# A fused decoder trunk on one core: the gate's narrow columns in four column groups at the entry of the second block, and a changed order of loads and emptyings there

## The chip, the cores and the metric

The kernel runs on one core of a Trainium2 chip. The metric is the device time of one execution in microseconds (us); less is better. Besides the times of several runs there is one profiled execution, from which all rows below are taken. The engines are TensorE (PE; its weight loads are PEld), VectorE (DVE), ScalarE (ACT), GpSimd (POOL) and SyncE (SP, which here only issues DMAs). An entry like DVEq or SPq is the sequencer or DMA queue of that engine.

## The reference

One inference step of a trunk of two layers, for a prompt of 1024 tokens and 8 samples of 8 tokens, 1088 columns in all (`T`), model width 1024. Layer 0 mixes with HGRN2 and differential attention, layer 1 with RWKV-7; each mixer is followed by a squared-ReLU MLP, each sub-layer is wrapped in a layer norm, and after the MLP comes a gated input embedding (`ple`). The part that matters here is the head of layer 1's mixer:

```python
x_prev = jnp.concatenate([shift0[:, None, :], x[:, :-1]], axis=1)
xx = x_prev - x
xr, xw, xk, xv, xa, xg = (x + xx * mix[m] for m in range(6))
r = xr @ rw_w_r          # 1024 x 1024 each
k = xk @ rw_w_k
v = xv @ rw_w_v
w = ... jnp.tanh(xw @ rw_w1) @ rw_w2 ...      # rw_w1: 1024 x 64
a = sigmoid(rw_a0 + (xa @ rw_a1) @ rw_a2)     # rw_a1: 1024 x 64
g = sigmoid(xg @ rw_g1) @ rw_g2               # rw_g1: 1024 x 160
```

## The kernel before

**Layout.** Activations stand feature-major: a tile of 128 partitions by 8 blocks (`KT`) of 1088 columns. A projection runs over the 8 blocks of its input and cuts the 1088 columns into three (`CUTS`: 364, 364, 360), one PSUM bank each; two sets of three banks (banks 0 to 2, and 3 to 5) are used in turn, and `job_free` tells when a set has been emptied. The order of each engine's work is written out by hand, with semaphores between engines; an engine does its instructions in that order, so an instruction that waits holds all behind it.

**Weights.** SP loads weights by 1024 columns into a ring of two slots (`load_unit`, L358), when `w_used` says the slot is free. For the large projections a weight and an input are each split into a high and a low part: ScalarE makes the high part (`split_w`, L893), VectorE the low part and frees the slot (`split_w`, L1393); the inputs go the same way (L1017 high, L1613 low). `dense` (L2141) then takes, for each block, nine matmuls: high by high, high by low, low by high, over three cuts.

**The entry of the second block.** After the last `ple` output VectorE makes, for each block k, the shifted difference and a mix (`mix`, L1590): first 8 for the gate (xg), then 16 for decay and rate (xw and xa in turn), then for r, k and v 8 each, where every mix is followed by the subtraction of the block before it (`low`, L1611).

- SP waits until all of `ple` is done (`ple_ct`, L426), then loads the gate's first 128 columns into a slot, its last 32 columns into `lora2`, and rw_w1 and rw_a1 into the other slot; the 32 columns and rw_a1 signal the same semaphore `g2_land`.
- TensorE waits for both (L2297) and runs the gate block by block (`hidden_in`, L2278): three matmuls with 128 weights, three with 32. Then a small transpose, then decay and rate in the same way, with 64 weights each. Then r, k and v: each 8 outputs by `dense`; during the last output each block frees its input (`read`, semaphore `xm_used`), so that VectorE can begin the next projection's mixes.
- ScalarE applies the gate's sigmoids (`hidden_out`, L986 and L987), stores the shift rows, and then, for each of r, k and v, splits the first weight, makes the 8 high parts of the input, and goes through the outputs: `split_w` of output t, `evacuate` (L996: copy out of PSUM, free the banks, store to a scratch tensor in DRAM) of output t - 1. The last output is emptied before the next projection begins. Tanh and copy of decay and rate (`hidden_out` 2 and 3) stand before the eighth block of r.

Of the kernel before, what the change touches and what calls it, by code (L numbers as in the profile page):

```python
# [132 lines left out]
def trunk_program(nc, a, o):  # L133

    with ExitStack() as ctx:
        def sb(name, cols, dt=F32, rows=P):
            return ctx.enter_context(nc.sbuf_tensor(name, [rows, cols], dt))
# [19 lines left out]
        par = sb("par", 256)  # L157
        causal = sb("causal", P)
        newmask = sb("newmask", 64)
        cst = sb("cst", 16)  # L160
# [20 lines left out]
        def carve(start, sizes, of=None):  # L181
# [61 lines left out]
        job_free = [sem(f"job_free{q}") for q in range(2)]  # L243
        (in_rows, in_x, in_misc, consts, par_tr, par_ok, xt_done, xt_copied, lam_ok,
         in_evac, hg_pre, hg_exp, hg_ready, gram_done, gram_used, kdt_done, kdt_ok, vm_ok, u_done,
         states_ok, s0_land, o_done, o_sq, ss_done, rinv_ok, hg_done, hg_stored,
         ko_done, ko_ok, kv_stored, qp_ok, qk_done, nmax_ok, probs_ok, w_ok, wtr_done, wt_ok, pv_done,
         ktr_done, kta_ok, ktd_ok, sqk_done, s_nmax, s_probs, s_comb, swt_done, swt_ok, attn_done, kv_used) = (sem(n) for n in (
            "in_rows in_x in_misc consts par_tr par_ok xt_done xt_copied lam_ok "
            "in_evac hg_pre hg_exp hg_ready gram_done gram_used kdt_done kdt_ok vm_ok u_done "  # L250
# [13 lines left out]
        rkv_st = [sem(f"rkv_st{n}") for n in range(4)]  # L264
        (sg_ok, sg_tr, sg_rows, shift_stored, xm_ok, xm_used, lora_ok, rw_masks, rkv_land, lora2_land, g2_land, ws_land,
         rw_mm, rw_dve, rw_act, rw_tr, rw_trc, gr_done, gr_used, pool_made, akv_done, tb_ok,
# [3 lines left out]
            sem(n) for n in (  # L270
            "sg_ok sg_tr sg_rows shift_stored xm_ok xm_used lora_ok rw_masks rkv_land lora2_land g2_land ws_land "
            "rw_mm rw_dve rw_act rw_tr rw_trc gr_done gr_used pool_made akv_done tb_ok "
# [79 lines left out]
        def _(sp):  # L352
# [72 lines left out]
            load_mlp(0)  # L425
            sp.wait_ge(ple_ct, 2 + KT)  # L426
            load_unit("lora", 0, 0, a["rw_g1"][0][:, 0:P])
# [5 lines left out]
            sp.dma_start(both[:, :, 0:64], a["rw_w1"][0].rearrange("(k p) c -> p k c", p=P)).then_inc(w_land[slot], 16)  # L433
            sp.dma_start(both[:, :, 64:P], a["rw_a1"][0].rearrange("(k p) c -> p k c", p=P)).then_inc(g2_land, 16)
            for name in "rkv":
# [58 lines left out]
        def _(pool):  # L494
# [87 lines left out]
            def norm(n):  # L582

                sq = squares[n % 2]
                for c, (lo, cols) in enumerate(CUTS):
                    for m in (0, 4):
                        pool.wait_ge(ln_sq, 4 * (3 * n + c) + (2 if m == 0 else 4))
                        pool.tensor_tensor(sq[:, m:m + 2, lo:lo + cols], sq[:, m:m + 2, lo:lo + cols],  # L588
                                           sq[:, m + 2:m + 4, lo:lo + cols], ALU.add)
                        pool.drain().then_inc(ln_sqsum, 1)  # L590

            norm(0)
            norm(1)
            pool.wait_ge(ple_ct, 2 + KT)
# [93 lines left out]
        def _(act):  # L688
# [20 lines left out]
            for k in range(KT):  # L709
                act.wait_ge(xt_done, k + 1)  # L710
                f(xs(xa, k), pset(k % 2), ACT.Copy).then_inc(xt_copied, 1)
            act.wait_ge(par_tr, 1)
            f(par[:, 0:112], bank(6, 112), ACT.Copy)
            f(par[:, P:P + 126], bank(6, 126, P), ACT.Copy)
            act.drain().then_inc(par_ok, 1)

# [269 lines left out]
            hidden_out(0, hid_g1, (0, P), ACT.Sigmoid)  # L986
            hidden_out(1, hid_g2[0:32, :], (0, 32), ACT.Sigmoid)  # L987
            act.wait_ge(sg_tr, 1)
# [7 lines left out]
            def evacuate(m, name, i, j):  # L996
# [4 lines left out]
                for src, lo, n in pieces(q):  # L1001
# [4 lines left out]
                              rows4[j]).then_inc(rkv_st[j], 16)  # L1006

            for m, name in enumerate("rkv"):
                split_w(name, 0, 0, ahead=m == 0)
                for k in range(KT):  # L1010
                    if m == 0 and k == KT - 1:
                        hidden_out(2, hid_wa[0:64, :], (0, 64), ACT.Tanh)
                        hidden_out(3, hid_wa[64:P, :], (64, P), ACT.Copy)
                        act.drain().then_inc(lora_ok, 1)
                        act.wait_ge(shift_stored, 32)
                    act.wait_ge(xm_ok, (3 + m) * KT + k + 1)
                    f(xs(r_hi, k), xs(mixed[1], k), ACT.Copy).then_inc(xhi_ok, 1)  # L1017
                for t in range(KT):
                    if t:
                        split_w(name, t // 4, t % 4)  # L1020
                        evacuate(m, name, (t - 1) // 4, (t - 1) % 4)
                evacuate(m, name, 1, 3)

# [163 lines left out]
        def _(v):  # L1187
# [11 lines left out]
            v.tensor_reduce(small[:, 19:20], lamv[:, 128:192], AX.X, ALU.add)  # L1199
            v.wait_ge(par_ok, 1)  # L1200
            lb = par[:, 250:254]
# [388 lines left out]
            def mix(n, k, m):  # L1590

                at = 64 + m * 8 + k
                v.scalar_tensor_tensor(out=xs(mixed[n], k), in0=xs(xa, k), scalar=par[:, at:at + 1],  # L1593
                                       in1=xs(lo8, k), op0=ALU.mult, op1=ALU.add).then_inc(xm_ok, 1)
# [10 lines left out]
            v.drain().then_inc(sg_ok, 1)  # L1605
            for k in range(KT):
                mix(1, k, 1)
                v.wait_ge(xm_used, k + 1)
                mix(0, k, 4)
            for n, m in enumerate((0, 2, 3)):  # L1610
# [224 lines left out]
        def _(pe):  # L1835
# [21 lines left out]
            pe.transpose(bank(6, 112), prow[0:112, 0:P], ident[0:112, 0:112])  # L1857
            pe.transpose(bank(6, 126, P), prow[0:126, P:2 * P], ident[0:126, 0:126]).then_inc(par_tr, 1)
            pe.wait_ge(xt_copied, KT)
# [436 lines left out]
            pe.wait_ge(w_land[slots[0][0]], slots[0][1] * 16 + 16)  # L2296
            pe.wait_ge(g2_land, 32)  # L2297
            for k in range(KT):
                hidden_in(k, k + 1, ((0, 0, P, ring, slots[0][0] * 1024, P, 0), (1, 0, 32, lora2, 0, 32, 0)))
            pe.drain().then_inc(w_used[slots[0][0]], 1)  # L2300
            pe.wait_ge(sg_ok, 1)
            pe.transpose(bank(7, P, 0, 0, 72), rows4[3][:, 0:72], ident[:, :]).then_inc(sg_tr, 1)
            for q in range(2):
                pe.wait_ge(job_free[q], job("lora", 0, 2 + q)[1] + 1)
            pe.wait_ge(w_land[slots[1][0]], slots[1][1] * 16 + 16)
            pe.wait_ge(sg_rows, 1)
            for k in range(KT):
                hidden_in(k, 8 + 2 * k + 2, ((0, 0, 64, ring, slots[1][0] * 1024, P, 1),
                                             (1, 64, P, ring, slots[1][0] * 1024 + 64, P, 0)))
            pe.drain().then_inc(w_used[slots[1][0]], 1)  # L2310
# [133 lines left out]
            def gate(p):  # L2444

                pe.wait_ge(g2_land, p * 32 + 64)
                for lo, n in SPANS:
                    mm(bank(5, n, lo), lora2[:, P:2 * P], hid_g1[:, lo:lo + n], True, False)
                    last = mm(bank(5, n, lo), lora2[0:32, 2 * P:3 * P], hid_g2[0:32, lo:lo + n], False, True)
                last.then_inc(gn_mm, 1)  # L2450
# [320 lines left out]
```

## Time and profile before

| | |
|---|---|
| median of 3 runs | 4170.25 us (4162.85 to 4170.65) |
| profiled execution | 4169.27 us |
| its span | 4167.8 us |
| mean granted clock of TensorE | 0.959 of full speed |
| TensorE busy | 3814.4 us (92%) |
| VectorE busy | 1651.2 us (40%) |
| ScalarE busy | 1165.9 us (28%) |
| GpSimd busy | 322.6 us (8%) |

The span runs from the first to the last instruction of the profiled execution; its own time is 1.47 us longer. Nearly all matmuls have the line L1837 (the helper `mm`), nearly all activations L703, and plain VectorE operations on two tensors L1189, so a group of instructions is told by its tiles and shapes: `big<-big,lora 128*32` is the gate's 32 columns. A plain fp32 matmul appears as two records, one of the split projections as one. In a timeline, the last bracket is the idle time of the engine before that row and what ended it. The ends of matmuls are modelled, so neighbouring rows may overlap a little.

### The profile page before, as it was taken

To read this page: it belongs to the slowest core of one execution; us is meant where nothing else is said; L and a number is where in the kernel's file an instruction comes from. 1 tells how busy PE (TensorE), PEld (TensorE's weight loads), DVE (VectorE), ACT (ScalarE), POOL (GpSimd) and SP (SyncE) were. 2 spreads that over 40 slices of the span, in tenths; PEclk is the share of its full clock that TensorE was granted. 3 is DMA by queue.
4 is the path that set the end of the run, shared out by engine and by line. 5 is a ranking of instruction groups with operands and counts; after the bars stand their busy time and mean duration, and the time that the engine had idled before them with its cause. 6 is when DMAs were issued, how large, how long until landed. Compare 5 with 4: busy or idle time off the path is not lost.

```text
span 4167.8 us, 83248 instructions
## 1 busy us (share of the span) xinstructions
PE 3814.4 (92%) x35967; PEld 3367.8 (81%) x35967; DVE 1651.2 (40%) x2287; ACT 1165.9 (28%) x1702; POOL 322.6 (8%) x486
## 2 busy tenths in 40 slices
PE   7989797969999999999899888888879999999988
PEld 5656564759899999989688776666658999999988
DVE  3444343534523232363622254555535423222362
ACT  3132323231312021231222244554432312121241
POOL 2111102020000000010400011111101000000010
PEclk9999899989999999999999898999989999999999
DMA  2222212031111111101122111000001111111101
GB/s 86 78 62 69 70 57 82 19 92 49 31 46 41 46 46 41 57 23 39 53 84 79 68 36 35 27 26 29 26 28 38 39 44 46 45 46 42 57 26 69
DMA packets 312444, 205.94 MB, mean 49 GB/s; under 512 B 26280, under 2 KB 298334, under 8 KB 312094
## 3 DMA queue, kind: packets, MB, share of 16 engines
q1 hardware_dynamic: 298416, 165.32, 13.5%
q0 software_dynamic: 9152, 21.77, 1.8%
q10 hardware_dynamic: 4526, 13.66, 0.8%
q8 instruction: 283, 4.64, 0.5%
q14 instruction: 67, 0.55, 0.0%
HBM read 173.66 MB, written 27.04 MB: 48 GB/s over the span
## 4 chain that ended last, share of the span: by engine, by line
PE 76%; DVE 8%; issue 6%; ACT 3%; SPq 2%; DVEq 1%; ACTq 1%; POOLq 1%; PEld 1%; DMA 0%; PEldq 0%; POOL 0%
PE ps L1837 75%; ACT big L703 2%; SPq L344 1%; DVE xa L1464 1%; SPq L328 1%; ACT ring L703 1%; DVE big L1593 1%; ACTq L810 1%; DVE big L1363 1%; DVE h_hi L1189 1%; DVE ring L1189 1%; DVE small L1339 1%; DVE big L1189 1%; PEld ps L1837 1%; DVEq L1341 0%
## 5 line engine op out<-in xcount | busy, mean ns | idle before, releaser
L1837 PE MATMUL ps<-h_hi,wparts 128*128 128x364 f32 (+1 forms) x4800 | 984.5, 331 | 10.2 <-DVE h_lo L1189 9.1
L1837 PEld LDWEIGHTS ps<-h_hi,wparts 128*128 128x128 f32 x4800 | 826.5, 189 | 13.4 <-issue 12.3
L1837 PE MATMUL ps<-x_lo,wparts 128*128 128x364 f32 (+1 forms) x3264 | 680.7, 332 | 37.3 <-DVE h_hi L1189 29.2
L1837 PEld LDWEIGHTS ps<-x_lo,wparts 128*128 128x128 f32 x3264 | 564.8, 190 | 42.4 <-issue 28.3
L1837 PE MATMUL ps<-x_hi,wparts 128*128 128x364 f32 (+1 forms) x2880 | 559.0, 329 | 1.5 <-ACT accum L703 1.5
L1837 PEld LDWEIGHTS ps<-x_hi,wparts 128*128 128x128 f32 x2880 | 489.8, 188 | 2.1 <-ACT accum L703 2.1
L703 ACT ACTIVATE big<-ps 128x512 f32<-128x512 f32 (+10 forms) x334 | 199.6, 621 | 956.1 <-PE ps L1837 501.7
L1837 PE MATMUL ps<-h_lo,wparts 128*128 128x364 f32 (+1 forms) x2016 | 461.0, 329 | 0.0
L703 ACT ACTIVATE wparts<-ring 128x1024 fp32r<-128x1024 f32 x192 | 192.1, 1002 | 843.0 <-PE ps L1837 822.0
L1837 PE MATMUL ps<-big 64*64 64x64 f32 (+6 forms) x7192 | 320.2, 264 | 74.7 <-DMA big<-in_cache_v 26.7
L1837 PEld LDWEIGHTS ps<-big 64*64 64x64 f32 (+3 forms) x7192 | 252.0, 144 | 147.6 <-issue 78.2
L1837 PEld LDWEIGHTS ps<-h_lo,wparts 128*128 128x128 f32 x2016 | 352.5, 188 | 0.8 <-issue 0.2
L1189 DVE TENSOR_TENSOR wparts<-ring,wparts 128x1024 fp32r<-128x1024 f32 x192 | 222.4, 1158 | 320.3 <-ACT wparts L703 304.5
L1837 PE MATMUL ps<-xa,ring 128*128 128x512 f32 (+3 forms) x960 | 337.0, 493 | 7.0 <-POOLq L564 3.4
L1837 PEld LDWEIGHTS ps<-xa,ring 128*128 128x128 f32 x960 | 163.0, 193 | 132.5 <-issue 98.9
L1189 DVE TENSOR_TENSOR accum<-accum 128x1088 f32<-128x1088 f32 x64 | 82.7, 1293 | 434.7 <-ACTq L942 434.4
L1837 PEld LDWEIGHTS ps<-ring 64*64 64x64 f32 x6016 | 170.1, 149 | 82.6 <-DVE ring L1189 35.6
L1837 PE MATMUL ps<-ring 64*64 64x64 f32 (+1 forms) x6016 | 192.4, 245 | 48.2 <-DVE ring L1189 19.8
L1189 DVE TENSOR_TENSOR big<-big 128x64 f32<-128x64 f32 (+7 forms) x354 | 198.7, 591 | 41.8 <-DMA big<-in_da_lam_k 18.3
L703 ACT ACTIVATE accum<-ps 128x728 f32<-128x728 f32 (+1 forms) x128 | 73.1, 624 | 466.3 <-PE ps L1837 465.3
L588 POOL TENSOR_TENSOR big<-big 128x728 f32<-128x728 f32 (+1 forms) x24 | 44.7, 1861 | 1854.5 <-ACT big L703 1847.0
L1189 DVE TENSOR_TENSOR big<-ps,big 128x512 f32<-128x512 f32 (+4 forms) x140 | 96.2, 720 | 214.1 <-PE ps L1837 106.2
(248 smaller groups left out, 3706.0 us busy)
## 6 DMA issues: line engine op xcount, KB each, us to landing
ring<-in_mlp_up SPq DMA_DIRECT2D x64, 512.0 KB, 4.0
ring<-in_mlp_down SPq DMA_DIRECT2D x64, 512.0 KB, 3.7
ring<-in_w_in_even SPq DMA_DIRECT2D x28, 512.0 KB, 7.0
rkv_scratch<-big ACTq DMA_DIRECT2D x24, 544.0 KB, 2.7
big<-rkv_scratch SPq DMA_DIRECT2D x24, 544.0 KB, 5.0
big<-in_cache_k SPq DMA_DIRECT2D x160, 64.0 KB, 1.9
big<-in_cache_v SPq DMA_DIRECT2D x160, 64.0 KB, 1.9
ring<-in_ple_gate SPq DMA_DIRECT2D x16, 512.0 KB, 3.6
```

The lines of the kernel that those rows point to most:

```text
L328: return [eng.value_load(pages[0:1, b * PAGES + g:b * PAGES + g + 1], min_val=0, max_val=a["cache_k"].shape[1] - 1) for g in mine]
L344: eng.dma_start(kv_slot(n)[:, g * P:(g + 1) * P], cache[bass.ds(page, 1), :, bass.ds(i, 1), :].rearrange("a p b d -> p (a b d)")).then_inc ...
L588: pool.tensor_tensor(sq[:, m:m + 2, lo:lo + cols], sq[:, m:m + 2, lo:lo + cols], sq[:, m + 2:m + 4, lo:lo + cols], ALU.add)
L703: return act.activation(out, in_, func, **kw)
L810: act.drain().then_inc(probs_ok, 1)
L1189: return v.tensor_tensor(out, x, y, op)
L1339: v.tensor_reduce(small[:, 24:25], bank(3, n), AX.X, ALU.max)
L1363: v.scalar_tensor_tensor(out=e["P1"][:, 0:n], in0=e["P0"][:, 0:n], scalar=small[:, 34:35], in1=e["P1"][:, 0:n], op0=ALU.mult, op1=ALU.add)
L1464: v.scalar_tensor_tensor(out=xs(xa, k, lo, cols), in0=xs(src, k, lo, cols), scalar=par[:, g + k:g + k + 1], in1=accum[:, lo:lo + cols], op ...
L1593: v.scalar_tensor_tensor(out=xs(mixed[n], k), in0=xs(xa, k), scalar=par[:, at:at + 1], in1=xs(lo8, k), op0=ALU.mult, op1=ALU.add).then_inc ...
L1837: return pe.matmul(out, lhsT, rhs, start=start, stop=stop, skip_group_check=True)
```

## The change

The 32 columns of the gate are no longer multiplied block by block. After blocks 3 and 7, TensorE takes the four blocks at once, block j in column group j (output partitions 32 j to 32 j + 31), so that four partial sums stand on the 128 partitions. ScalarE copies them out unchanged; a matmul with a stack of four 32 x 32 identities (`stack4`, built by GpSimd in the tile `causal`, which is no longer needed then) adds them after block 3 of decay and rate, and ScalarE then applies the sigmoid. SP no longer waits for `ple_ct`; rw_a1 gets a semaphore of its own, `a1_land`. VectorE runs its decay mixes two ahead of its rate mixes, since `xm_used` now comes in fours. The tanh and copy of decay and rate move from before block 7 of r to before block 1. The emptying of the last output of r and of k moves to before block 5 of the next projection's high parts. Two start-up semaphores (`par_tr`, `par_ok`) are merged into others.

```diff
@@ sync
             load_mlp(0)
-            sp.wait_ge(ple_ct, 2 + KT)
             load_unit("lora", 0, 0, a["rw_g1"][0][:, 0:P])
...
-            sp.dma_start(both[:, :, 64:P], a["rw_a1"][0]...).then_inc(g2_land, 16)
+            sp.dma_start(both[:, :, 64:P], a["rw_a1"][0]...).then_inc(a1_land, 16)
@@ gpsimd
             norm(0)
+            pool.tensor_tensor(stack4, ident[:, 0:32], ident[:, 32:64], ALU.add)
+            for m in (2, 3):
+                pool.drain()
+                pool.tensor_tensor(stack4, stack4, ident[:, 32 * m:32 * m + 32], ALU.add)
             norm(1)
@@ scalar
             hidden_out(0, hid_g1, (0, P), ACT.Sigmoid)
-            hidden_out(1, hid_g2[0:32, :], (0, 32), ACT.Sigmoid)
+            hidden_out(1, hid_g2, (0, P), ACT.Copy)
...
+            act.wait_ge(rest_mm, 1)
+            f(hid_g2[0:32, 0:1024], bank(6, 1024, 0, 0, 32), ACT.Sigmoid)
+            f(hid_g2[0:32, 1024:T], bank(5, TS, 360, 0, 32), ACT.Sigmoid)
             for m, name in enumerate("rkv"):
                 split_w(name, 0, 0, ahead=m == 0)
                 for k in range(KT):
-                    if m == 0 and k == KT - 1:
+                    if m == 0 and k == 1:
                         hidden_out(2, hid_wa[0:64, :], (0, 64), ACT.Tanh)
                         hidden_out(3, hid_wa[64:P, :], (64, P), ACT.Copy)
                         act.drain().then_inc(lora_ok, 1)
+                    if m == 0 and k == KT - 1:
                         act.wait_ge(shift_stored, 32)
+                    if m and k == 5:
+                        evacuate(m - 1, "rkv"[m - 1], 1, 3)
                     act.wait_ge(xm_ok, (3 + m) * KT + k + 1)
                     f(xs(r_hi, k), xs(mixed[1], k), ACT.Copy).then_inc(xhi_ok, 1)
                 for t in range(KT):
                     if t:
                         split_w(name, t // 4, t % 4)
                         evacuate(m, name, (t - 1) // 4, (t - 1) % 4)
-                evacuate(m, name, 1, 3)
+            evacuate(2, "v", 1, 3)
@@ vector
-            for k in range(KT):
-                mix(1, k, 1)
-                v.wait_ge(xm_used, k + 1)
-                mix(0, k, 4)
+            for k in range(KT + 2):
+                if k < KT:
+                    mix(1, k, 1)
+                if k >= 2:
+                    v.wait_ge(xm_used, k - 1)
+                    mix(0, k - 2, 4)
@@ tensor
-            pe.wait_ge(g2_land, 32)
+            pe.wait_ge(g2_land, 16)
             for k in range(KT):
-                hidden_in(k, k + 1, ((0, 0, P, ring, slots[0][0] * 1024, P, 0), (1, 0, 32, lora2, 0, 32, 0)))
+                pe.wait_ge(xm_ok, k + 1)
+                for b, (lo, cols) in enumerate(CUTS):
+                    at = slots[0][0] * 1024 + k * P
+                    last = mm(bank(b, cols), ring[:, at:at + P], xs(mixed[0], k, lo, cols), k == 0, k == KT - 1)
+                if k == KT - 1:
+                    last.then_inc(job_done, 1)
+                if k % 4 == 3:
+                    for b, (lo, cols) in enumerate(CUTS):
+                        for j in range(4):
+                            at = (k - 3 + j) * 32
+                            last = mm(bank(3 + b, cols, 0, 32 * j, 32 * j + 32), lora2[:, at:at + 32],
+                                      xs(mixed[0], k - 3 + j, lo, cols), k == 3, k == KT - 1)
+                    if k == KT - 1:
+                        last.then_inc(job_done, 1)
+                    pe.drain().then_inc(xm_used, 4)
...
             pe.wait_ge(w_land[slots[1][0]], slots[1][1] * 16 + 16)
+            pe.wait_ge(a1_land, 16)
             pe.wait_ge(sg_rows, 1)
             for k in range(KT):
-                hidden_in(k, 8 + 2 * k + 2, ((0, 0, 64, ring, slots[1][0] * 1024, P, 1),
-                                             (1, 64, P, ring, slots[1][0] * 1024 + 64, P, 0)))
+                hidden_in(k, KT + (4 + 2 * k if k < 6 else 9 + k), ((0, 0, 64, ring, slots[1][0] * 1024, P, 1),
+                                                                    (1, 64, P, ring, slots[1][0] * 1024 + 64, P, 0)))
+                if k == 3:
+                    for out, lo, cols in ((bank(6, 512, 0, 0, 32), 0, 512), (bank(7, 512, 0, 0, 32), 512, 512),
+                                          (bank(5, TS, 360, 0, 32), 1024, TS)):
+                        last = mm(out, stack4, hid_g2[:, lo:lo + cols])
+                    last.then_inc(rest_mm, 1)
@@ tensor, gate(p)
-                pe.wait_ge(g2_land, p * 32 + 64)
+                pe.wait_ge(g2_land, p * 32 + 48)
```

## Rows read from the trace of the kernel before

**Rows 1.** The page: busy time of each engine, and the chain's shares.

```profile
PE 3814.4 (92%) x35967; PEld 3367.8 (81%) x35967; DVE 1651.2 (40%) x2287; ACT 1165.9 (28%) x1702; POOL 322.6 (8%) x486
...
PE 76%; DVE 8%; issue 6%; ACT 3%; SPq 2%; DVEq 1%; ACTq 1%; POOLq 1%; PEld 1%; DMA 0%; PEldq 0%; POOL 0%
```

**Rows 2.** Timeline of TensorE, 1987 to 2044: start, us, what, [idle before <-releaser].

```profile
1987.13 3.46 PE L1837 MATMUL ps<-big,ring 128*128 128x364 f32 x6 [10.46 <-DMA ring<-in_rw_a]
1990.52 2.02 PE L1837 MATMUL ps<-big,lora 128*32 128x364 f32 x6
...
2021.93 15.48 PE L1837 MATMUL ps<-big,ring 128*64 128x364 f32 x96 [1.03 <-ACTq L990]
2043.57 1.27 PE L1837 MATMUL ps<-x_lo,wparts 128*128 128x364 f32 x3 [6.17 <-ACT big L703]
```

**Rows 3.** Windows: length, busy PE, PEld, DVE, ACT, POOL, PEclk, DMA share, GB/s.

```profile
1987.13:2020.40 33.27, 33.20 (x96) 13.82 (x96) 32.71 (x29) 1.16 (x3) 27.61 (x43) 0.96 0.00 0
2057.80:2141.80 84.00, 84.00 (x504) 83.69 (x503) 8.70 (x7) 14.34 (x20) 0.00 (x0) 1.00 0.24 85
2141.80:2148.62 6.82, 0.00 (x0) 0.03 (x1) 3.92 (x4) 4.30 (x5) 0.00 (x0) 0.88 0.41 145
2148.62:2166.60 17.98, 15.60 (x74) 14.41 (x75) 17.05 (x14) 7.62 (x7) 0.00 (x0) 0.86 0.02 7
```

**Rows 4.** Timeline of VectorE from the gate's first mix to r's subtractions.

```profile
1981.90 1.35 DVE L1593 SCALAR_TENSOR_TENSOR big<-xa,par,big 128x1088 f32<-128x1088 f32 x1
...
2000.22 1.35 DVE L1593 SCALAR_TENSOR_TENSOR big<-xa,par,big 128x1088 f32<-128x1088 f32 x1
...
2001.92 20.29 DVE L1593 SCALAR_TENSOR_TENSOR big<-xa,par,big 128x1088 f32<-128x1088 f32 x16
2024.65 1.35 DVE L1593 SCALAR_TENSOR_TENSOR big<-xa,par,big 128x1088 f32<-128x1088 f32 x1 [2.44 <-PE ps L1837]
...
2031.43 1.28 DVE L1189 TENSOR_TENSOR h_hi<-big,x_lo 128x1088 fp32r<-128x1088 f32 x1
...
2043.75 1.28 DVE L1189 TENSOR_TENSOR h_hi<-big,x_lo 128x1088 fp32r<-128x1088 f32 x1
```

**Rows 5.** Timelines of VectorE (the last `ple` weight) and SP (the last entry load).

```profile
1964.68 0.42 DVE L1189 TENSOR_TENSOR wparts<-ring,wparts 128x256 fp32r<-128x256 f32 x1
...
1981.98 1.48 SPq L434 DMA_DIRECT2D ring<-in_rw_a  x1
```

**Rows 6.** Timeline of TensorE in the sample attention of the first head.

```profile
460.23 1.92 PE L1837 MATMUL ps<-big 128*32 128x512 f32 x16
```

**Rows 7.** Groups by shape, TensorE, 420 to 560: out<-in, count, busy us, mean ns.

```profile
L1837 PE MATMUL ps<-xa,ring 128*128 128x512 f32 x76 | 37.8, 621 | 0.3 <-issue 0.3
```

**Rows 8.** Timeline of ScalarE: end of the gate; decay and rate.

```profile
2020.38 1.28 ACT L703 ACTIVATE big<-ps 32x728 f32<-32x728 f32 x3 [0.81 <-PE ps L1837]
...
2042.41 2.26 ACT L703 ACTIVATE big<-ps 64x728 f32<-64x728 f32 x4
```

**Rows 9.** Timelines of ScalarE, VectorE, TensorE from r to k; k to v.

```profile
2131.04 0.34 ACTq L1005 DMA_DIRECT2D rkv_scratch<-big  x1
2141.83 1.14 ACT L703 ACTIVATE big<-ps 128x728 f32<-128x728 f32 x2 [10.86 <-PE ps L1837]
...
2143.48 1.06 ACT L703 ACTIVATE wparts<-ring 128x1024 fp32r<-128x1024 f32 x1 [0.51 <-issue]
...
2131.34 1.35 DVE L1593 SCALAR_TENSOR_TENSOR big<-xa,par,big 128x1088 f32<-128x1088 f32 x1 [9.54 <-PE ps L1837]
2144.57 1.23 DVE L1189 TENSOR_TENSOR wparts<-ring,wparts 128x1024 fp32r<-128x1024 f32 x1 [11.88 <-ACT wparts L703]
...
2161.98 2.55 DVE L1189 TENSOR_TENSOR h_hi<-big,x_lo 128x1088 fp32r<-128x1088 f32 x2
...
2163.32 0.77 PE L1837 MATMUL ps<-x_lo,wparts 128*128 128x364 f32 x3 [0.71 <-DVE h_hi L1189]
...
2253.35 1.22 DVE L1189 TENSOR_TENSOR wparts<-ring,wparts 128x1024 fp32r<-128x1024 f32 x1 [11.88 <-ACT wparts L703]
```

More of the change, by code:

```diff
@@ L158, in trunk_program @@
         causal = sb("causal", P)
+        stack4 = causal[:, 0:32]
         newmask = sb("newmask", 64)
@@ L243, in trunk_program @@
         job_free = [sem(f"job_free{q}") for q in range(2)]
-        (in_rows, in_x, in_misc, consts, par_tr, par_ok, xt_done, xt_copied, lam_ok,
+        (in_rows, in_x, in_misc, consts, xt_done, xt_copied, lam_ok,
          in_evac, hg_pre, hg_exp, hg_ready, gram_done, gram_used, kdt_done, kdt_ok, vm_ok, u_done,
@@ L248, in trunk_program @@
          ktr_done, kta_ok, ktd_ok, sqk_done, s_nmax, s_probs, s_comb, swt_done, swt_ok, attn_done, kv_used) = (sem(n) for n in (
-            "in_rows in_x in_misc consts par_tr par_ok xt_done xt_copied lam_ok "
+            "in_rows in_x in_misc consts xt_done xt_copied lam_ok "
             "in_evac hg_pre hg_exp hg_ready gram_done gram_used kdt_done kdt_ok vm_ok u_done "
@@ L264, in trunk_program @@
         rkv_st = [sem(f"rkv_st{n}") for n in range(4)]
[L265 removed]
+        (sg_ok, sg_tr, sg_rows, a1_land, rest_mm, shift_stored, xm_ok, xm_used, lora_ok, rw_masks, rkv_land, lora2_land, g2_land, ws_land,
          rw_mm, rw_dve, rw_act, rw_tr, rw_trc, gr_done, gr_used, pool_made, akv_done, tb_ok,
@@ L270, in trunk_program @@
             sem(n) for n in (
-            "sg_ok sg_tr sg_rows shift_stored xm_ok xm_used lora_ok rw_masks rkv_land lora2_land g2_land ws_land "
+            "sg_ok sg_tr sg_rows a1_land rest_mm shift_stored xm_ok xm_used lora_ok rw_masks rkv_land lora2_land g2_land ws_land "
             "rw_mm rw_dve rw_act rw_tr rw_trc gr_done gr_used pool_made akv_done tb_ok "
@@ L433, in _ @@
             sp.dma_start(both[:, :, 0:64], a["rw_w1"][0].rearrange("(k p) c -> p k c", p=P)).then_inc(w_land[slot], 16)
-            sp.dma_start(both[:, :, 64:P], a["rw_a1"][0].rearrange("(k p) c -> p k c", p=P)).then_inc(g2_land, 16)
+            sp.dma_start(both[:, :, 64:P], a["rw_a1"][0].rearrange("(k p) c -> p k c", p=P)).then_inc(a1_land, 16)
             for name in "rkv":
@@ L711, in _ @@
                 f(xs(xa, k), pset(k % 2), ACT.Copy).then_inc(xt_copied, 1)
-            act.wait_ge(par_tr, 1)
+            act.wait_ge(xt_done, KT + 1)
             f(par[:, 0:112], bank(6, 112), ACT.Copy)
             f(par[:, P:P + 126], bank(6, 126, P), ACT.Copy)
-            act.drain().then_inc(par_ok, 1)
+            act.drain().then_inc(xt_copied, 1)
             def rsqrt_mean(dst, src, n, eps):
@@ L1199, in _ @@
             v.tensor_reduce(small[:, 19:20], lamv[:, 128:192], AX.X, ALU.add)
-            v.wait_ge(par_ok, 1)
+            v.wait_ge(xt_copied, KT + 1)
             lb = par[:, 250:254]
@@ L1857, in _ @@
             pe.transpose(bank(6, 112), prow[0:112, 0:P], ident[0:112, 0:112])
-            pe.transpose(bank(6, 126, P), prow[0:126, P:2 * P], ident[0:126, 0:126]).then_inc(par_tr, 1)
+            pe.transpose(bank(6, 126, P), prow[0:126, P:2 * P], ident[0:126, 0:126]).then_inc(xt_done, 1)
             pe.wait_ge(xt_copied, KT)
```

## The prediction

> **What bounds the kernel.** I read the page first: TensorE is busy for 92% of the span and makes up 76% of the chain that ended last; no other engine is above 40% [rows 1]. So time is to be had where TensorE stands still or runs at its lower clock. The timeline of TensorE around the entry of the second block shows three such places. It starts the gate's projection at 1987.13 after 10.46 us in which it waited for a DMA [rows 2]. It starts the r projection at 2043.57 after 6.17 us in which it waited for ScalarE [rows 2]. Between r and k it stands for 6.82 us, and the first output of k then takes until 2166.60, 17.98 us, where seven outputs in a row take 84.00, or 12.0 each [rows 3]. The same stretch comes again between k and v (two in all).
>
> The timeline of VectorE tells who feeds TensorE there. Its mixes run without a break from 1981.90 to 2022.2 [rows 4]; only then does it wait. In the first output of each projection a block of input costs it a mix and a subtraction, pitch (2043.75 - 2031.43)/5 = 2.46 us for blocks 1 to 6 [rows 4], against 1.5 us of TensorE (12.0/8). VectorE is the hidden bound of the whole entry, and a saving on TensorE counts only as far as VectorE, or ScalarE between them, lets it.
>
> **The change part by part.**
>
> *Loads.* Without the hold they wait only for their ring slots; the second one comes free when VectorE has split the last weight, 1964.68 + 0.42 [rows 5]. The last load went out at 1981.98 + 1.48 and held TensorE until 1987.13 [rows 2, 5], some 5 us from issue to landing; it now lands near 1972. In SP's queue only the r weights stand behind it, and they wait for a slot. TensorE then starts on the first mix, 1981.90 + 1.35 = 1983.25 [rows 4].
>
> *Gate.* Before, 96 records (48 matmuls, two records each) took 33.20 us [rows 3]: 8 blocks of a wide and a narrow group, 2.02 us each [rows 2], and a first group at 3.46 because the clock had fallen. The 8 wide groups stay. The 24 narrow matmuls come in two packs of 12, in four column groups. The nearest row is the sample attention: 16 records of 128*32 with 512 columns in 1.92 us [rows 6], where records of that length on the full array cost 37.8/76 = 0.50 [rows 7], 8.0 us for 16. So four run as one there. A pack has 24 records of 364: 24 x 0.12 x 364/512 = 2.05 us; the ends are 2.05 and, if nothing overlaps, 4 x 2.02 = 8.1 (not below, the columns must stream). I take 2.05, since that row has the same width, the same order and four different moving operands. Schedule: blocks 0 to 3 end at 1993.3 (the fourth mix is ready near 1991.3, pitch (2000.22 - 1981.90)/7 = 2.62), pack to 1995.4, blocks 4 to 7 until 2003.5 (last mix 2000.22 + 1.35), pack to 2005.6. ScalarE's 1.28 us of copies [rows 8] and the hop to TensorE: it goes on at 2007.2, where it did at 2021.93 [rows 2].
>
> *Decay and rate projections.* VectorE is not earlier: its 16 mixes still take 20.29 us from 2001.92 [rows 4], 1.27 each, and the packed release is there before it asks (2005.6 against its twelfth mix at 2015.9). In the new order block 0 is ready after four mixes (2007.0), block 3 after ten (2014.6). A block costs 15.48/8 = 1.94 [rows 2]. So block 3 ends at 2016.6, the summing of the four groups, 1088 columns in narrow matmuls as in [rows 2], takes 2.0, and blocks 4 to 7 end at 2026.3 instead of 2037.4.
>
> *ScalarE* now waits for that sum (2018.6) and empties it in some 1.3 us; behind the wait stand the first r weight and the first copy. Both are wanted by VectorE after its first r mix, near 2023.4: hidden. Its next wait is for the projections (2026.3), moved from block 7 to block 1; the four emptyings cost 2.26 [rows 8], so the copy of block 1 (1.11) ends near 2029.9.
>
> *First output of r.* Its mixes can begin when VectorE is through, 2022.2 instead of 2024.65 [rows 4]. The subtraction of block 1 would then be due at 2028.9 (2031.43 less 2.47) but waits for that copy: 2029.9. From it to block 6 is 2043.75 - 2031.43 = 12.32, so block 6 starts at 2042.2. A first output ends 4.6 after that start (2166.60 against 2161.98 [rows 3, 9]): 2046.8 instead of 2057.80 [rows 3]. **Entry: 11.0 us.** Nothing is left of TensorE's packing as such: VectorE is the next late one.
>
> *Boundaries.* Before, ScalarE emptied r's last output at 2141.83, and only at 2143.48 split k's first weight [rows 9]; VectorE, done with its first mix at 2131.34 + 1.35, sat 11.88 us for it [rows 9]. Now ScalarE goes from its store at 2131.04 straight to that split: 2131.5 to 2132.5. VectorE starts its split at 2132.7 instead of 2144.57, 11.9 earlier, and the rest of its chain follows at the same pitch; output 0 of k ends at 2154.7. TensorE allows 2141.80 + 12.0 = 2153.8, so VectorE still sets it, by 0.9. **11.9 us each**; the second boundary shows the same 11.88 [rows 9]. The emptying put at block 5 takes 2143.48 - 2141.83 = 1.65 of ScalarE: by then (2143.7) r's last output is done, and the copy behind it has 2.46 until it is used. Cost 0 to 1.65; I take 0. Output 1 wants its weight split right then; ScalarE and VectorE do it by 2154.0.
>
> *The rest.* Three small additions on GpSimd, busy for 8% [rows 1], and two semaphores merged: 0.
>
> *The clock in paced stretches.* In output 0 of k TensorE paused 0.71 us before a block and went on at full pace (three matmuls in 0.77 [rows 9], where they took 1.27 after the long idle [rows 2]); the stretch's mean of 0.86 [rows 3] comes from its start after the long idle. So I leave the paced blocks at the upper level of 2.4 GHz. The Trainium skill, "TensorE: Matmul & The Clock Gate", section "A second HAM failure mode: psum-queue depth-cycling", says that frequent short pauses between groups of matmuls can make the clock swing between its levels; by that the sum would be that of the second case below. The rows show no such swing, but only over a few pauses.
>
> **Sum.** 11.0 + 11.9 + 11.9 = 34.8 us. The profiled execution took 4169.27 (span 4167.8), 0.98 below the median of three, 4170.25: 4169.27 - 34.8 = 4134.5.
>
> **Rivals.**
> 1. *Forecast*, 4134.5 (bounds of its small terms and the scatter of the runs, which reaches from 6.4 below the profiled execution to 1.4 above it: 4127 to 4139). Chance 0.74.
> 2. *The clock swings in the paced stretches.* At 1.2 GHz a block takes 3.0 instead of 1.5, slower than VectorE's 2.46 by 0.54: seven blocks in r, four each in k and v, 15 x 0.54 = 8.1. 4142.6. For it: seven pauses in a row are more than any row shows. Against: TensorE regained the clock there within 6 us of starting (0.86 over 17.98 us [rows 3]). 0.11.
> 3. *The column groups do not overlap.* Two packs of 8.1: the gate ends at 2017.2, the wait of ScalarE for the sum at 2028.7, and VectorE's split, due at 2024.7, waits until 2031.2; r's first output ends near 2056.8. Entry 1.0, total 24.8: 4144.5. Against: [rows 6]. 0.06.
> 4. *The boundaries keep their idle*: what holds the first split is not ScalarE's order but the weight or a slot. Then 11.0 alone: 4158.3. Against: the idle is put down to ScalarE's split [rows 9]. 0.05, with 0.01 of it within 0.2%.
> 5. *Slower: the clock falls at each of the three paced outputs and stays down over whole outputs after it*, since TensorE's short pauses replace one long idle and its long run-up. An output costs 12.0 more there. Three such outputs eat the gain (36.0), a fourth makes it slower. With two after each of three: 4134.5 + 72 = 4206.5. Against: after r's first output, seven at 1.00 [rows 3]. 0.02.
> 6. Unforeseen, gain lost: 0.02, no change.
>
> **How the numbers follow.** A measurement of this kernel tells 0.2%, 8.3 us, from no change. Faster: 0.74 + 0.11 + 0.06 + 0.04 = 0.95; within 0.2%: 0.03; slower: 0.02. The time is the likeliest case's. The range takes that case's bounds and reaches up into the second: 4127 to 4143; cases 3 to 6 lie outside.
>
> **What would show it.** Right: the wait for the DMA before the gate is gone and it starts near 1983.3; packs of 24 records of 128*32 in about 2 us; the decay and rate projections end near 2026; r's first output ends near 2047; no idle of 7 us before k and v, whose first outputs end about 13 us after the last of the one before; VectorE with no wait of 11.9 for a split. Wrong: records of 0.33 us in the packs; a granted clock under 0.9 in the paced stretches; VectorE still waiting for ScalarE at the boundaries, now for the emptying at block 5; TensorE idle after the first outputs, for a weight that came late.

## The result, and the profile after

| | before | changed |
|---|---|---|
| first comparison: median (runs) | 4170.45 us (4) | 4118.99 us (4, 4116.93 to 4126.15) |
| ratio | | 0.9888 (0.9875 to 0.9902) |
| profiled execution, span | 4169.27, 4167.8 | 4119.22, 4117.7 |
| TensorE busy, granted clock | 3814.4, 0.959 | 3784.3, 0.967 |
| later comparisons: median (runs), ratio | 4164.98 (23) | 4130.76 (6), 0.9906 (0.9888 to 0.9923) |
| | 4167.54 (11) | 4123.85 (6), 0.9900 (0.9881 to 0.9918) |

The kernel became faster, at first by 51.5 us, which puts it 15.5 below the predicted 4134.5 and 8.0 below the range's lower end, 4127; in two later comparisons the medians differ by 34.2 and 43.7. The trace says where the difference lies. Cut into three stretches, up to the end of the last `ple` output, from there to the end of the v projection (nearly all that the change touches: the two start-up semaphores, GpSimd's three additions and one semaphore count lie outside), and the rest, the windows are as follows. First the kernel before, then the changed one (columns: length; busy PE, PEld, DVE, ACT, POOL; PEclk; DMA share; GB/s).

```profile
0.00:1976.67 1976.67, 1821.77 (x11416) 1558.12 (x11416) 767.28 (x1298) 489.41 (x717) 165.95 (x339) 0.97 0.19 55
1976.67:2359.72 383.05, 346.42 (x1922) 317.16 (x1921) 134.17 (x114) 82.33 (x103) 42.88 (x63) 0.96 0.21 70
2359.72:4167.76 1808.04, 1646.17 (x22630) 1492.50 (x22630) 749.74 (x875) 594.15 (x882) 113.80 (x84) 0.95 0.13 39
```

```profile
0.00:1967.30 1967.30, 1812.94 (x11416) 1554.10 (x11416) 767.76 (x1298) 489.98 (x717) 167.73 (x342) 0.97 0.20 55
1967.30:2316.13 348.83, 332.43 (x1927) 308.37 (x1927) 134.02 (x114) 83.67 (x105) 44.59 (x63) 0.99 0.22 74
2316.13:4117.71 1801.58, 1638.93 (x22631) 1486.82 (x22630) 750.46 (x875) 594.67 (x882) 113.83 (x84) 0.96 0.13 40
```

The changed stretch is 34.2 us shorter (383.05 to 348.83), where the sum was 34.8. The other 15.9 us lie in code that does the same work: 9.4 ahead of the stretch and 6.5 behind it. Ahead of it TensorE has the same 11416 matmul records and is busy 8.8 us less; behind it, 7.2 us less with some 22630. The same matmuls took less time because more of them ran at the upper clock: the two digits of PEclk hardly show it, but summed from the trace's record of the granted clock, the lower level, 1.2 GHz, held for 129.7 us ahead of the stretch before and for 105.8 in the changed kernel, and behind the stretch for 181.0 and 160.7.

The entry itself, in the timeline of TensorE of the changed kernel, answers to [rows 2]:

```profile
1974.02 7.34 PE L1849 MATMUL ps<-big,ring 128*128 128x364 f32 x18 [6.72 <-DVE big L1603]
1981.96 2.10 PE L1849 MATMUL ps<-big,ring 128*128 128x364 f32 x6 [0.60 <-DVE big L1603]
1983.98 2.04 PE L1849 MATMUL ps<-big,lora 128*32 128x364 f32 x24
...
1994.28 2.04 PE L1849 MATMUL ps<-big,lora 128*32 128x364 f32 x24
...
1997.95 10.08 PE L1849 MATMUL ps<-big,ring 128*64 128x364 f32 x48 [1.08 <-ACTq L994]
2007.96 2.02 PE L1849 MATMUL ps<-big,causal 128*32 128x512 f32 x6
2009.90 8.20 PE L1849 MATMUL ps<-big,ring 128*64 128x364 f32 x48
2018.65 0.77 PE L1849 MATMUL ps<-x_lo,wparts 128*128 128x364 f32 x3 [0.55 <-ACT big L707]
2022.36 0.76 PE L1849 MATMUL ps<-x_lo,wparts 128*128 128x364 f32 x3 [1.95 <-DVE h_hi L1199]
```

The wait for a DMA is gone; what ends the first idle time is VectorE's first mix. A pack of 24 narrow records takes 2.04 us, the summing of the groups 2.02. r begins 0.55 us after decay and rate, where it stood for 6.17, and from its second block on waits for VectorE's subtractions.

At the boundary from r to k the rows that answer to [rows 9] are these, of VectorE, ScalarE and TensorE:

```profile
2111.69 1.35 DVE L1603 SCALAR_TENSOR_TENSOR big<-xa,par,big 128x1088 f32<-128x1088 f32 x1 [9.53 <-PE ps L1849]
2112.96 1.22 DVE L1199 TENSOR_TENSOR wparts<-ring,wparts 128x1024 fp32r<-128x1024 f32 x1
...
2111.84 1.07 ACT L707 ACTIVATE wparts<-ring 128x1024 fp32r<-128x1024 f32 x1 [0.51 <-issue]
...
2124.12 1.12 ACT L707 ACTIVATE big<-ps 128x728 f32<-128x728 f32 x2
2125.30 0.34 ACTq L1009 DMA_DIRECT2D rkv_scratch<-big  x1
2125.68 1.12 ACT L707 ACTIVATE x_lo<-big 128x1088 fp32r<-128x1088 f32 x1 [0.45 <-DVE big L1603]
...
2122.41 0.73 PE L1849 MATMUL ps<-x_lo,wparts 128*128 128x364 f32 x3 [0.26 <-issue]
```

VectorE splits the weight directly behind its mix, without the 11.88 us of before; ScalarE empties r's last output among the copies, and its next copy still waits for VectorE. TensorE stands for 0.26 us instead of 6.82.

### The profile page after: what moved, and what is told of

The parts are those of the page before. It is cut to its first block, busy times and chain, and to the rows that moved or that the text cites. A ratio compares the mean times of both kernels' runs of the same rounds, so it can differ in the third digit from the quotient of the medians.

```text
span 4117.7 us, 83268 instructions
## 1 busy us (share of the span) xinstructions
PE 3784.3 (92%) x35973; PEld 3349.3 (81%) x35973; DVE 1652.2 (40%) x2287; ACT 1168.3 (28%) x1704; POOL 326.2 (8%) x489
## 4 chain that ended last, share of the span: by engine, by line
PE 75%; DVE 8%; issue 6%; ACT 3%; SPq 2%; DVEq 1%; ACTq 1%; POOLq 1%; PEld 1%; PEldq 0%; DMA 0%; POOL 0%
PE ps L1849 74%; ACT big L707 2%; DVE xa L1474 1%; SPq L345 1%; DVE big L1603 1%; SPq L329 1%; ACT ring L707 1%; DVE h_hi L1199 1%; ACTq L814 1%; DVE big L1373 1%; DVE ring L1199 1%; DVE small L1349 1%; PEld ps L1849 1%; DVEq L1351 1%; DVE big L1199 0%
## 5 line engine op out<-in xcount | busy, mean ns | idle before, releaser
L1849 PEld LDWEIGHTS ps<-x_lo,wparts 128*128 128x128 f32 x3264 | 560.5, 188 | 24.9 <-issue 14.9
```

The lines of the kernel that those rows point to most:

```text
L1849: return pe.matmul(out, lhsT, rhs, start=start, stop=stop, skip_group_check=True)
```

## The experiments

Two theories were set against each other. A: the change is worth the 34 us of its own stretch, and the rest of the first difference is where TensorE's clock happened to be low in unchanged code. B: the 16 us belong to the change. The table gives what every profile shows; "entry" is from the end of `ple` to the end of r's first output, "stretch" from the end of `ple` to the end of v, so that it contains the entry; "ahead" and "behind" are what lies before and after the stretch.

| profile | ahead | entry | stretch | behind | median (runs) |
|---|---|---|---|---|---|
| before | 1976.67 | 81.13 | 383.05 | 1808.04 | |
| changed | 1967.30 | 70.85 | 348.83 | 1801.58 | |
| e1 before again | 1977.86 | 81.09 | 383.01 | 1804.66 | 4166.26 (11) |
| e2 changed again | 1976.01 | 70.92 | 348.90 | 1804.89 | 4130.76 (6) |
| e3 boundaries only | 1973.32 | 81.27 | 359.26 | 1804.74 | 4140.02 (6) |
| e4 semaphores only | 1983.31 | 81.12 | 383.03 | 1801.39 | 4163.16 (11) |
| e5 no packs | 1976.66 | 77.20 | 355.18 | 1805.37 | 4138.75 (1) |
| e6 late tanh | 1971.77 | 78.55 | 356.54 | 1790.49 | 4120.34 (1) |
| e7 loads held | 1978.83 | 70.91 | 348.89 | 1798.01 | 4127.24 (1) |
| e8 no boundaries | 1977.75 | 70.82 | 372.74 | 1801.49 | 4149.89 (6) |
| e9 changed, third | 1967.33 | 70.91 | 348.89 | 1798.00 | 4123.85 (6) |
| e10 shifts early | 1973.45 | 62.43 | 340.06 | 1806.45 | 4118.62 (6) |
| e11 before, filled start | 1972.72 | 81.24 | 383.16 | 1790.95 | 4155.56 (11) |
| e12 changed, filled start | 1980.14 | 70.90 | 348.89 | 1800.09 | 4130.63 (5) |

**e1, e2 and e9: the two kernels again, unchanged.**

> The kernel before once more, unchanged. Theory A (the change itself is worth some 34 us, read from the two traces between 1967 and 2280 us; the other 16 come from where TensorE's clock happened to fall in unchanged code): its times spread by some 7 to 10 us or more from run to run, and this execution's first head (up to 615 us) need not take the time of the first profiled one; some executions come near 4160. Theory B (the 16 us belong to the change): times stay at 4170 within 2 us, with now and then one at 4163, and the low stretches of the clock in the first 615 us are the same as in the first profile.

> The changed kernel once more, unchanged. Theory A: the times spread over 4117 to 4137, and in some executions the first head is as long as before's. Theory B: the times stay at 4117 to 4126 and the first 615 us are again some 9 us shorter than before's.

> The changed kernel a third time, to settle its median beside that of before on one chip. Theory A: 32 to 40 us below before's median (ratio 0.9905 to 0.9923), single times over a spread of 15 to 20 us; stage from the end of ple to the end of the three projections 34 us shorter as in every profile so far. Theory B: 50 us below (0.988).

The stretch is the same to 0.1 us in every profile of a kernel; what lies ahead and behind is not. The kernel before took 4157.90 to 4174.17 in e1, ratio 1.0003 (0.9993 to 1.0014) to its own runs beside it. Its single times in all comparisons span 4153.33 to 4179.67, those of the changed kernel 4109.68 to 4133.14. Ahead of the entry the changed kernel had 1967.30, 1976.01 and 1967.33: in e2 as long as before's. The spread that A asked for is there. B's times in e1, 4170 within 2 us, did not come; in e2 the lowest time, 4109.68, lies below what either theory gave. A's 32 to 40 us, stated for e9, were not met there (43.7); the interval of e9's ratio, 0.9881 to 0.9918, reaches into A's 0.9905 to 0.9923 and just leaves out B's 0.988. The means of all runs of the two kernels up to e9, 4166.5 (58) and 4123.7 (16), differ by 42.8, with a standard error of 2: less than B's 50, and 8.6 more than the stretch. That remainder is taken up with e11 and e12.

**e3: only the boundaries.**

```diff
                 for k in range(KT):
...
+                    if m and k == 5:
+                        evacuate(m - 1, "rkv"[m - 1], 1, 3)
                     act.wait_ge(xm_ok, (3 + m) * KT + k + 1)
...
-                evacuate(m, name, 1, 3)
+            evacuate(2, "v", 1, 3)
```

> Before, with only the emptying of the last output of r and of k moved behind block 5 of the next projection. Both theories: the idle of 6.8 and 7.2 us before k and v is gone and the two stretches are 11.9 and 11.6 us shorter, 23.5 together. Theory A: the median is 4170 - 23.5 = 4147, give or take 7. Theory B, if the rest of the extra gain hangs on the new start-up semaphores: 4147 as well, with the first 615 us as in before; if it hangs on the boundaries: 4137 or less.

Ratio 0.9938 (0.9923 to 0.9952), 25 us. The stretch is 23.8 us shorter and the entry as before (81.27). For the median 4147 was expected, worked out from 4170, and 4140.02 came, at the edge of the 7 allowed; from the 4165.0 of before's runs beside it, 23.8 less would be 4141.2. B's other reading, 4137 or less, did not come.

**e4: only the start-up semaphores.**

```diff
-            act.wait_ge(par_tr, 1)
+            act.wait_ge(xt_done, KT + 1)
...
-            act.drain().then_inc(par_ok, 1)
+            act.drain().then_inc(xt_copied, 1)
...
-            v.wait_ge(par_ok, 1)
+            v.wait_ge(xt_copied, KT + 1)
```

> Before, with only the two start-up semaphores merged into others, which is the sole part of the change that works in the first 615 us. Theory A: 4170 give or take 7, no difference that can be told. Theory B: some 4161, with the first head 9.4 us shorter.

Ratio 0.9995 (0.9986 to 1.0003), which leaves at most 5.8 us for a gain, and the part ahead of the entry is 1983.31, the longest of all. The 9.4 us do not come from the semaphores.

**e5: the packs undone.**

```diff
-                if k % 4 == 3:
-                    for b, (lo, cols) in enumerate(CUTS):
-                        for j in range(4):
...
+                for b, (lo, cols) in enumerate(CUTS):
+                    last = mm(bank(3 + b, cols, 0, 0, 32), lora2[:, k * 32:k * 32 + 32],
+                              xs(mixed[0], k, lo, cols), k == 0, k == KT - 1)
```

> The changed kernel with the gate's 32 columns block by block in one column group again, their sigmoid straight from PSUM, and no summing matmul; all else as changed. The entry (end of the last ple output to the end of r's first output) took 81.1 us before and 70.9 changed. Theory A (packing moves the end of the gate, and through the tanh's place the whole first output of r): the gate ends 10.9 us later, decay and rate 7.3 later, and the entry takes 77 to 78. Rival (VectorE alone sets the entry, the packing is hidden): 71 to 72.

(The sigmoid reads PSUM again, and the summing matmul is left out.) 77.20: the packs are worth 6.3 us of the entry. VectorE did not hide them: the gate ends 11.3 us later against the end of `ple` than in the changed kernel, decay and rate 6.6 later, and with them the tanh that stands in ScalarE's way.

```profile
2018.53 15.48 PE L1846 MATMUL ps<-big,ring 128*64 128x364 f32 x96 [1.03 <-DVE big L1600]
2034.56 0.77 PE L1846 MATMUL ps<-x_lo,wparts 128*128 128x364 f32 x3 [0.55 <-ACT big L707]
```

**e6: the tanh late again.**

```diff
-                    if m == 0 and k == 1:
+                    if m == 0 and k == KT - 1:
                         hidden_out(2, hid_wa[0:64, :], (0, 64), ACT.Tanh)
```

> The changed kernel with tanh and copy of decay and rate before block 7 of r again instead of block 1. Theory A (TensorE cannot begin r until these free the PSUM banks, and then runs its first output alone and from the lower clock): r starts some 14 us after decay and rate end, and the entry takes 78 to 79 instead of 70.9. Rival (VectorE's last subtraction sets it either way): 71 to 72.

78.55. The timeline of TensorE shows the wait: decay and rate end at 2022.6, and r stands until ScalarE has freed the banks, then starts at the lower clock (three matmuls in 1.27 us; 0.77 in the changed kernel).

```profile
2014.39 8.20 PE L1849 MATMUL ps<-big,ring 128*64 128x364 f32 x48
2036.66 1.27 PE L1849 MATMUL ps<-x_lo,wparts 128*128 128x364 f32 x3 [14.08 <-ACT big L707]
```

e5 and e6 give back 6.3 and 7.7 us of the 10.3: they lie in one chain and do not add up to the whole.

**e7: the loads held back again.**

```diff
+            sp.wait_ge(ple_ct, 2 + KT)
             load_unit("lora", 0, 0, a["rw_g1"][0][:, 0:P])
```

> The changed kernel with SP waiting for the end of ple before the entry's loads again. Theory A: TensorE starts the gate 3 to 4 us later, but VectorE's pace swallows most of it, and the entry takes 72 to 73 instead of 70.9. Rival (every us of the start counts): 74 to 75.

Both missed: 70.91, nothing lost. TensorE, in the rows of its timeline, starts 1.47 us later against the end of `ple` and at the lower clock; the gate ends 0.8 us later, and then decay and rate, whose blocks wait for VectorE, take 9.24 for their first half where they took 10.08, and are level again.

```profile
1987.02 10.05 PE L1850 MATMUL ps<-big,ring 128*128 128x364 f32 x24 [8.19 <-DMA lora<-in_rw_g]
...
2010.32 9.24 PE L1850 MATMUL ps<-big,ring 128*64 128x364 f32 x48 [1.08 <-ACTq L995]
```

With rw_a1 on a semaphore of its own, the gate no longer waits for the last of the four loads, so holding them costs 1.47 us instead of 3.7, and VectorE's pace takes that in.

**e8: the boundaries undone.** In the changed kernel the emptying stands after each projection again.

```diff
-                    if m and k == 5:
-                        evacuate(m - 1, "rkv"[m - 1], 1, 3)
...
-            evacuate(2, "v", 1, 3)
+                evacuate(m, name, 1, 3)
```

> The changed kernel with the last output of r and of k emptied before the next projection begins, as before. Both: the entry stays at 70.9 and the two boundaries take back 23.5 us. Theory A (the parts add up, and the rest of the first difference was the clock's scatter): the median is some 10 us below before's, ratio 0.9975, give or take 0.0015. Theory B (the change carries 16 us more than the three places show): 26 us below, ratio 0.994.

The stretch loses 23.9 us (372.74) and the entry keeps its 10.3 (70.82); the pause before k is back.

```profile
2139.40 1.24 PE L1847 MATMUL ps<-x_lo,wparts 128*128 128x364 f32 x3 [6.83 <-DVE h_hi L1197]
```

The ratio is 0.9952 (0.9933 to 0.9971), 20 us with an interval from 12 to 28: A's 10 us lies just outside, B's 26 inside. The two readings do not settle it: the stretch says 10.3, the total more.

**e10: less work for VectorE, and ScalarE's order changed with it.** Seven shifted differences are taken during `ple`, ScalarE splits r's first weight before it waits for the gate's sum, and tanh and copy stand before block 3.

```diff
+                    if layer == 0 and t + 1 < KT:
+                        for s in (0, 1, 2) if t == 2 else (t,):
+                            shift(s)
...
             for k in range(KT):
-                tt(d3[:, k, 1:TP], x3[:, k, 0:TP - 1], x3[:, k, 1:TP], ALU.subtract)
-                v.drain()
+                if k == KT - 1:
+                    shift(k)
+                    v.drain()
                 mix(0, k, 5)
...
+            split_w("r", 0, 0, ahead=True)
             act.wait_ge(rest_mm, 1)
...
-                    if m == 0 and k == 1:
+                    if m == 0 and k == 3:
```

> The changed kernel with less of VectorE's work in the entry: seven of the eight shifted differences are taken during ple, each after its own output, where VectorE idles; ScalarE splits r's first weight before it waits for the gate's sum; and tanh and copy stand before block 3 of r. Theory A (VectorE's chain sets the entry): the gate starts 1 us sooner after the end of ple and r's first output ends some 9 us sooner: entry 61 to 63 us instead of 70.9, median 7 to 10 us below the changed kernel's. Rival (TensorE's own work and its start at the lower clock now set it): entry 66 or more, median at most 5 us lower.

The entry takes 62.43, 8.4 us less than changed, and the median is 4118.62, ratio to before 0.9879 (0.9862 to 0.9897), 5.2 us below e9 in the same comparison. The entry came as A said (61 to 63); the gain of the median fell short of A's 7 to 10 and is just above the rival's 5. It has the lowest median of all versions. VectorE is busy 59.20 us in the entry instead of 67.15, but since ScalarE's split and tanh moved in the same run, the 8.4 are not shown to be VectorE's alone. Its timeline shows TensorE without a pause in the gate now, and r's first four blocks without one:

```profile
1979.05 9.71 PE L1860 MATMUL ps<-big,ring 128*128 128x364 f32 x24 [5.61 <-DVE big L1612]
1988.69 2.04 PE L1860 MATMUL ps<-big,lora 128*32 128x364 f32 x24
1990.84 7.58 PE L1860 MATMUL ps<-big,ring 128*128 128x364 f32 x24
...
2020.83 0.77 PE L1860 MATMUL ps<-x_lo,wparts 128*128 128x364 f32 x3 [0.55 <-ACT big L707]
...
2027.38 0.77 PE L1860 MATMUL ps<-x_lo,wparts 128*128 128x364 f32 x3 [0.29 <-DVE h_hi L1201]
```

**e11 and e12: eight small matmuls in a wait at the start,** in the kernel before and in the changed one.

```diff
                 if p == 0:
+                    for _ in range(8):
+                        mm(bank(7, P), ident[:, :], ident[:, :])
                     pe.wait_ge(consts, 2)
```

> Before, with eight small matmuls of the identity by itself (their result is not used) in the wait of TensorE for GpSimd's constants near 35 us, so that the clock has less reason to fall there. Theory A1 (the gain beyond the 34 us of the three places comes from the clock in the first head, by way of this wait): no low stretch before 60 us, the first head shorter by some 5, median 4159 to 4163, and the spread of the times smaller. Rival A2 (the clock's low stretches fall anywhere in the unchanged code, this wait being one of many): median within 3 us of before's, spread as wide.

> The changed kernel with the same eight matmuls. Theory A1: the two filled kernels differ by 33 to 36 us, since the first head is now alike. Rival A2: they differ by 39 to 46 us, as the two kernels have in the pooled runs so far (4166.5 and 4123.7 in the mean).

In the profile of before, TensorE's 3.36 us of idle time there is followed by a slow run of matmuls; filled, it is not. The first row is of before, the next two of e11, the last of e1, which is before again, unfilled:

```profile
38.14 28.06 PE L1837 MATMUL ps<-xa,ring 128*128 128x364 f32 x80 [3.36 <-POOLq L564]
```

```profile
34.24 1.95 PE L1837 MATMUL ps<-ident 128*128 128x128 f32 x16
38.13 25.00 PE L1837 MATMUL ps<-xa,ring 128*128 128x364 f32 x80 [1.95 <-POOLq L564]
```

```profile
38.09 25.00 PE L1837 MATMUL ps<-xa,ring 128*128 128x364 f32 x80 [1.36 <-POOLq L564]
```

The 80 records take 28.06 us in before's profile and 25.00 in e11's, but 25.00 in e1's too. The wait differs from execution to execution: it was 3.33 to 3.42 us in the profiles of before, e3, e4 and e10, with 26.47 to 28.06 us for the records behind it, and 0.57 to 2.45 in the ten others, with 25.00 in each. So what happens there is worth some 3 us at most, and is no mark of either kernel. Before became faster by the filling, ratio 0.9974 (0.9965 to 0.9983), 10 us in the median, more than this place can give and below A1's 4159 to 4163; its times spread as widely as before's (14.6 and 15.1 us). The changed kernel did not become faster (4130.63, ratio to before 0.9912). So the two filled kernels differ by 24.9 in the medians and by 25.9 in the means (4154.5 and 4128.6, standard error 2.3), while their stretches differ by 34.3 as ever. Neither expectation held: A1 said 33 to 36, A2 39 to 46. In e11's own profile most of the time was gained behind the stretch (1790.95, 14 to 17 us less than in the two profiles of before) and 4 to 5 ahead of it, so A1's way is not shown either. What the pair does show is that the part outside the stretch does not go with the change alone: eight small matmuls at the start turn it from 8.6 us in favour of the changed kernel to 8.4 against it.

## Why the prediction was right and wrong

**Right: the mechanism, and each of its terms to 1.2 us.** Counted from the end of `ple` (1976.67 in the working, 1967.30 here):

| step | predicted | measured |
|---|---|---|
| gate starts | 6.6 | 6.7 |
| a pack | 2.05 | 2.04 |
| gate ends (second pack) | 28.9 | 29.0 |
| decay and rate end | 49.6 | 50.8 |
| first output of r ends | 70.1 | 70.9 |
| entry, gain | 11.0 | 10.3 |
| each boundary, gain | 11.9 | 12.0 |
| sum | 34.8 | 34.2 |

The boundary's 12.0 is half of what the stretch gained behind the entry (34.2 less 10.3); e3 gives 23.8 for the two, e8 23.9. Decay and rate are 1.2 late: their first four blocks, which the working already had waiting for VectorE's mixes, take 10.08 instead of 9.4, and the last four 8.20 instead of 7.7; of it 0.7 reaches the end of r's first output. That VectorE paces the entry once packs and tanh are in place is shown by e7, where a later gate costs nothing; e10, where less work for VectorE goes with 8.4 us less, agrees, but moves ScalarE's work too. By e5 and e6 the packs and the early tanh are needed as well (6.3 and 7.7). Two slips in the working change nothing: by its own terms the fourth mix of the gate is ready at 1991.1, not 1991.3, and the gate of rival 3 ends at 2017.6, not 2017.2.

**Wrong: the scatter of the runs, and with it the range.** The forecast's bounds took the scatter from three runs: "from 6.4 below the profiled execution to 1.4 above it". The first comparison's median lay 15.5 below the forecast. The step that failed is to take the sum of the three places for the difference of the totals: "the rest: 0" was right for the semaphores, by e4, but the clock of TensorE in code that the change does not touch was left out without a word; the working weighs the clock for the paced stretches alone. Up to the entry one and the same work of TensorE took 1967.30 to 1983.31 us in the profiles, behind it 1790.49 to 1808.04, and the difference is the busy time of the same matmuls. It goes with the time at the lower clock: ahead of the entry that was 105.8 us in the shortest of these and 150.2 in the longest, behind the stretch 136.8 (e6) and 181.0 (before). The changed kernel's first window, shown with the result, stands at one end of this spread, and e4's at the other:

```profile
0.00:1983.31 1983.31, 1830.22 (x11416) 1562.80 (x11416) 767.50 (x1298) 489.18 (x717) 165.84 (x339) 0.96 0.19 54
```

It is 16.0 us longer, and TensorE is busy 17.3 us more in it; VectorE and ScalarE are as busy in both. So a total of this kernel carries some 15 us of the clock's own on either part, and the 0.2% that the forecast took for what a measurement can tell (8.3 us) is too little for four runs on each side. That the first comparison fell outside the range was in part luck: the median of e2, 4130.76, lies inside it, that of e9, 4123.85, does not, and 11 of the 16 times of the changed kernel lie below 4127.

**The rivals.** The column groups do overlap (2.04 us a pack); e5, which spends rival 3's time in the gate but has no sum to wait for, keeps 3.9 us of the entry's gain, where the rival gave 1.0. The boundaries did lose their idle, and nothing stayed slow over whole outputs (r's outputs 1 to 7 still take 84.0). The swing of the clock in paced stretches, priced at 8.1, came once, in r's first output, in one of the seven profiles with this order, e12. The length of the pause does not tell it from the others: the clock fell there behind a pause of 2.00 us, and stayed at 1.00 in e2, e7 and e9 behind pauses of 2.01, 2.01 and 2.02. In k and v no profile with the moved emptyings shows it. Here are r's first output in the changed kernel and r's outputs 1 to 7 behind it, and then the first output in e12 (windows, columns as above):

```profile
2018.65:2038.15 19.50, 13.80 (x73) 12.00 (x74) 16.99 (x14) 9.73 (x10) 3.75 (x7) 1.00 0.20 54
2038.15:2122.15 84.00, 84.00 (x505) 83.70 (x503) 17.68 (x15) 19.93 (x25) 0.00 (x0) 1.00 0.29 97
```

```profile
2031.50:2051.04 19.54, 15.97 (x73) 14.60 (x74) 16.91 (x14) 9.71 (x10) 3.80 (x8) 0.83 0.19 54
```

With the clock at 0.83 in the mean TensorE is busy 2.2 us longer, and the output takes 19.54 instead of 19.50. So what the Trainium skill says in "TensorE: Matmul & The Clock Gate", section "A second HAM failure mode: psum-queue depth-cycling", that short pauses between groups of matmuls can make the clock swing, agrees with one profile, as a single fall and return, and not with the six others. The price that the prediction gave it, 3.8 of the 8.1 for r, was wrong: the clock was low for a part of the output only, and the blocks fell behind VectorE for a while, then caught up in what had been pauses.

**What stays open.** Why the clock is low for longer in the unchanged code of one execution or one kernel than of another. By the means of their runs beside before's, less what the stretch gained, there are left 8.6 us for the changed kernel (standard error 2), 9 for e8 (3), 6 for e10 (3), 2 for e3 (3) and 11 for e11 (2), which has none of the change; between the filled kernels it is 8.4 the other way. In the profiles, the parts ahead and behind together take 3778.7 us in the mean of five with the old entry and 3775.1 in that of nine with the changed one, with a standard error of 4.7: no difference that can be told. The place is known in part: in every profile the lower clock comes in the same stretches, among them 250 to 290, 440 to 500 and 900 to 945 us (granted clock 0.79, 0.82 and 0.70 before, 0.79, 0.86 and 0.71 changed). e4 takes the semaphores out of question; what makes the low clock last longer was not found.

## What to carry to other kernels

Where two engines hand blocks to each other, find the pitch of the slower one first: here 2.46 us of VectorE against 1.5 of TensorE foretold the entry's gain to 0.7 us. It did not foretell that holding the loads would cost nothing (e7). Emptying a finished output belongs behind the first blocks of the next stage, when the engine that empties it also feeds that stage; two such moves gave 24 us. And compare changes of a per cent by the stage they touch, in the traces, where two executions agree to 0.1 us; the totals need many more runs than four.

## What the runs showed of the hardware that was not expected

Forecast, but measured here for the first time with these shapes: four narrow matmuls in four column groups ran as one, 24 records in 2.04 us, where six records of a single group take 2.02 (e5), so that the 24 would take 8.1 one after the other. Not expected: the times of one and the same kernel of 4.2 ms spread over 23 us (changed) and 26 us (before), and in the profiles the parts with unchanged code, which spread over 16.0 and 17.6 us, go with the time at the lower clock. And eight small matmuls of an unused product, 1.95 us of work inside a wait at 34 us, changed the median by 10 us in one version and not at all in another. Not expected either: r's first output, paced by VectorE, took the same time with TensorE's clock at 0.83 in the mean as at 1.00 (19.54 us and 19.50).
